# Odd cores on 256 tokens on every engine, and late weight blocks in two transfers of rows

**Profile.** The page is one execution under the profiler, slowest core; times in us unless marked ns, Lnnn a source line. Parts: engine busy times, 40 slices in busy tenths (PEclk is TensorE's granted clock), DMA queues, the critical chain, the costliest instruction groups (busy, mean ns, idle before and its releaser), DMA issues.

```text
span 921.0 us, 12499 instructions; the slowest of 8 cores (867.6 to 921.0 us)
## 1 busy us (share of the span) xinstructions
PE 834.3 (91%) x3718; PEld 624.2 (68%) x3718; DVE 722.2 (78%) x842; ACT 601.2 (65%) x771; POOL 63.2 (7%) x59
## 2 busy tenths in 40 slices
PE   8999999999999999997788999999999777777896
PEld 6887787788888888886656656656566445444554
DVE  4768789986776645677489999999999777787894
ACT  6735786545457632675387888888978667666783
POOL 0000234300000321000000000000000000000023
PEclk9999999999999999999778899999999999999998
DMA  8954443433343444599898999999999999999990
GB/s 262 328 183 171 151 165 142 138 137 138 137 138 138 142 173 125 174 320 333 306 327 281 311 332 342 336 339 334 338 334 333 334 339 336 340 332 354 425 375 23
DMA packets 34484, 236.43 MB, mean 257 GB/s; under 512 B 3824, under 2 KB 4080, under 8 KB 6512
## 3 DMA queue, kind: packets, MB, share of 16 engines
q1 hardware_dynamic: 34272, 235.07, 74.6%
q10 hardware_dynamic: 144, 0.52, 0.2%
HBM read 235.06 MB, written 0.52 MB: 256 GB/s over the span
## 4 chain that ended last, share of the span: by engine, by line
PE 48%; DVE 14%; issue 13%; SPq 9%; ACT 8%; DMA 7%; DVEq 0%; ACTq 0%; POOL 0%; POOLq 0%
SPq L557 9%; DVE lo L1032 8%; DMA raw<-in_w_down 7%; PE ps L1681 6%; PE ps L1683 6%; PE ps L1682 6%; ACT w_hi L620 5%; PE ps L1675 3%; PE ps L1677 3%; PE ps L1676 3%; PE ps L1895 2%; PE ps L1863 2%; DVE t L1107 2%; PE ps L1896 2%; PE ps L1864 2%
## 5 line engine op out<-in xcount | busy, mean ns | idle before, releaser
L1032 DVE TENSOR_TENSOR lo<-raw,w_hi 128x1024 fp32r<-128x1024 f32 x426 | 511.3, 1239 | 114.6 <-ACT w_hi L620 112.6
L620 ACT ACTIVATE w_hi<-raw 128x1024 fp32r<-128x1024 f32 x428 | 437.9, 1052 | 125.7 <-DMA raw<-in_w_down 46.3
L1895 PE MATMUL ps<-w_hi,a_stat 128*128 128x512 f32 x256 | 110.5, 432 | 37.1 <-DVE lo L1032 36.8
L1681 PE MATMUL ps<-u,w_hi 128*128 128x512 f32 x320 | 127.0, 397 | 2.3 <-DVE lo L1032 2.3
L1683 PE MATMUL ps<-u,lo 128*128 128x512 f32 x320 | 124.8, 390 | 0.0
L1682 PE MATMUL ps<-u,w_hi 128*128 128x512 f32 x320 | 124.7, 390 | 0.0
L1863 PE MATMUL ps<-w_hi,x_stat 128*128 128x512 f32 x256 | 111.1, 434 | 13.3 <-DVE lo L1032 11.4
L1895 PEld LDWEIGHTS ps<-w_hi,a_stat 128*128 128x128 f32 x256 | 48.4, 189 | 86.0 <-issue 79.9
L1864 PE MATMUL ps<-lo,x_stat 128*128 128x512 f32 x256 | 102.7, 401 | 0.0
L1896 PE MATMUL ps<-lo,a_stat 128*128 128x512 f32 x256 | 101.6, 397 | 0.0
L1863 PEld LDWEIGHTS ps<-w_hi,x_stat 128*128 128x128 f32 x256 | 49.3, 192 | 57.4 <-issue 50.7
(11 more groups left out here) (228 smaller groups left out, 992.5 us busy)
## 6 DMA issues: line engine op xcount, KB each, us to landing
raw<-in_w_up SPq DMA_DIRECT2D x64, 1024.0 KB, 14.5
raw<-in_w_down SPq DMA_DIRECT2D x64, 1024.0 KB, 33.2
raw<-in_w_in SPq DMA_DIRECT2D x54, 1024.0 KB, 5.4
raw<-in_w_out SPq DMA_DIRECT2D x16, 1024.0 KB, 10.2
raw<-in_w_pg SPq DMA_DIRECT2D x15, 1024.0 KB, 28.4
raw<-in_xT SPq DMA_DIRECT2D x3, 1024.0 KB, 17.4
raw<-in_xT SPq DMA_DIRECT2D x4, 256.0 KB, 6.6
raw<-in_w_in SPq DMA_DIRECT2D x4, 256.0 KB, 6.8
```

Source lines behind the costliest of these rows:

```text
L620: act.activation(w_hi[:, hf % STAGES, :], raw_half(hf), ACT.Copy).then_inc(w_hi_ready, 1)
L1032: v.tensor_tensor(lo_half(hf), raw, hi.bitcast(F32), ALU.subtract).then_inc(w_lo_ready, 1)
L1681: pe.matmul(out[:, whole], hi[:, w], u[:, k, 0, whole], start=first, stop=False)
L1895: pe.matmul(ps[:, bank, :], stat[:, k + i, :], hi[:, w], start=k + i == first, stop=False)
```

**Timings so far.**

| what | value |
|---|---|
| time, median of 3 | 921.75 us (921.72 to 922.48) |
| profiled execution, own time | 922.54 us |
| its span, slowest core (core 0) | 921.0 us |
| spans of even cores 0, 2, 4, 6 | 921.0, 920.1, 918.6, 917.8 us |
| spans of odd cores 1, 3, 5, 7 | 869.0, 872.1, 867.6, 868.3 us |
| core 0 busy: TensorE, VectorE, ScalarE | 834.3, 722.2, 601.2 us |
| moved by core 0 | 236.43 MB, mean 257 GB/s |
| core 0 from 350 to 400 us | DMA share 0.60, 190 GB/s |
| core 0 from 650 to 700 us | VectorE busy 46.85 of 50 us, 336 GB/s |
| core 1 from 750 to 800 us | VectorE busy 38.71 of 50 us, 341 GB/s |

**Task.**

```python
u = rmsnorm(h, g_mix)                                  # h: 512 tokens x 2048
z = u @ w_in                                           # all projections of the mixers
# 8 HGRN2 heads and 4 GLA heads: decayed recurrence over the tokens, per-head norm, gate
h = h + y @ w_out                                      # 2048 x 2048
m = rmsnorm(h, g_mlp) @ w_up                           # 2048 x 8192
h = h + jnp.square(jax.nn.relu(m)) @ w_down            # 8192 x 2048
gate = jax.nn.sigmoid(rmsnorm(h, g_ple) @ w_pg)        # 2048 x 2048
h = h + gate * (p @ w_pp)                              # 256 x 2048
out = rmsnorm(h, g_final)
```

**Change tried.**

`program(t0)` now holds the whole program of an engine and is emitted twice, with t0 = 0 for even and t0 = 256 for odd cores, behind a branch on the core's number. On odd cores every tile operation of the projections and of the recurrences, on all engines, takes tokens 256 to 511 alone. From the second group of W_up on, each weight block but the last two of the list is loaded in two transfers, cut at row 64 on even and at row 104 on odd cores. Near the end the fold of the last group of W_pg is moved into the middle of a raw product, its copy one step earlier, one square product five steps later, and GpSimd's second group of adds behind a late split.

```diff
+EVEN_ROWS, ODD_ROWS = 64, 104
-PG_STEPS = ((5, 9, 10, 12, 13, 17), (4, 8, 9, 11, 12, 15), (3, 7, 8, 8, 10, 12), (0, 2, 3, 4, 5, 8))
-PG_COPY = (3, 3, 3, 1)
+PG_STEPS = ((5, 9, 10, 12, 13, 17), (4, 8, 9, 11, 12, 20), (3, 7, 8, 8, 10, 12), (0, 2, 3, 4, 5, 8))
+PG_COPY = (3, 3, 3, 0)
...
+        n_shared = list(first for first, _ in items).index(H_UP + 2 * KT)
...
-            landings[slot] += n > 2
+            landings[slot] += (n > 2) + (n_shared <= n < len(items) - 2)
...
+                elif n >= n_shared:
+                    sp.dma_start(dst[0:cut, :], src[0:cut, :]).then_inc(landed[slot], 16)
+                    sp.dma_start(dst[cut:, :], src[cut:, :]).then_inc(landed[slot], 16)
                 else:
                     sp.dma_start(dst, src).then_inc(landed[slot], 16)
...
+            for n in range(n_code):
+                load(n, *items[n], P)
+            core = sp.partition_id()
+            with sp.If(core % 2 < 1):
+                loads(EVEN_ROWS)
+            with sp.Else():
+                loads(ODD_ROWS)
...
+            def program(t0):
+                toks, past, first_tile = slice(t0, S), slice(t0, HIST), t0 // P
...
-                act.activation(u[:, k, 0, :], rooms[slot_of[x_item[k // 4]]][:, k % 4 * S:(k % 4 + 1) * S],
+                    act.activation(u[:, k, 0, toks], rooms[slot_of[x_item[k // 4]]][:, k % 4 * S + t0:(k % 4 + 1) * S],
                                ACT.Identity, scale=col(C_MIX + k)).then_inc(u_hi_ready, 1)
...
-                    v.tensor_tensor(zt(j), ps[:, j, :], rs_u[:, :], ALU.mult).then_inc(z_evac, 1)
+                        v.tensor_tensor(zt(j, t0, S - t0), ps[:, j, toks], rs_u[:, toks], ALU.mult).then_inc(z_evac, 1)
...
-                v.scalar_tensor_tensor(t[:, s, 2, :], t[:, s, 0, :], 0.0, t[:, s, 1, :], ALU.min, ALU.subtract)\
+                    v.scalar_tensor_tensor(t[:, s, 2, toks], t[:, s, 0, toks], 0.0, t[:, s, 1, toks], ALU.min, ALU.subtract)\
                     .then_inc(gk_dve[s], 1)
...
-                for i in range(NT):
+                    for i in range(first_tile, NT):
                     mm = pe.transpose(ps[:, 7, i * P:(i + 1) * P], src(i), ident)
...
+                    if hf == H_ALL - 2:
+
+                        raw_product(hf, (0, 1))
+                        pe.wait_ge(g_min, PG_GROUPS - 2)
+                        fold_group(PG_GROUPS - 1, (PG_GROUPS - 1) % 2, 16, fold_rs[:, :])
+                        raw_product(hf, (2, 3))
...
+            core = pe.partition_id()
             with pe.If(core % 2 < 1):
-                projections(0)
+                program(0)
             with pe.Else():
-                projections(S - SHORT)
+                program(S - SHORT)
```

More of the change, by code:

```diff
@@ L507, in _, with load @@
             sp.dma_start(cols[:, :], io["cols"]).then_inc(cols_landed, 16)
-            for n, (first, what) in enumerate(items):
+            def load(n, first, what, cut):
                 slot = slot_of[n]
@@ L537, in _ @@
                     dst, src = what(dst)
[L538 to L542, removed]
+                if n < 2:
+                    return
+                if n == 2:
+                    x_dst, x_src = rooms[slot_of[0]], pieces(io["xT"][0], 4)
+                    w_dst, w_src = rooms[slot_of[1]], pieces(items[1][1](rooms[slot_of[1]])[1], 4)
                     own_src = pieces(src, 2)
@@ L561, in _, with loads @@
                     sp.dma_start(w_alpha[:, :], io["w_gla_gate"]).then_inc(wa_landed, 16)
+            def loads(cut):
+                for n, (first, what) in enumerate(items):
+                    if n >= n_code:
+                        load(n, first, what, cut)
+            for n in range(n_code):
[5 more added lines that the diff above has]
+                loads(ODD_ROWS)
             for b in range(2):
@@ L570, in _ @@
             pool.memset(scan_ones[:, :], 1.0).then_inc(ones_set, 1)
[L571 to L600, removed]
+            def program(t0):
+                toks, past, first_tile = slice(t0, S), slice(t0, HIST), t0 // P
+                pool.memset(z[:, :, t0:t0 + PAD], 0.0)
+                pool.memset(k_own[:, :, 0:OWN], 0.0)
+                pool.memset(A[:, :, :], 0.0).then_inc(init_pool, 1)
+                def gla_keys(j):
+                    s, n = j % 2, j // 2
+                    pool.wait_ge(gk_act[s], 8 * n + 4)
+                    pool.tensor_tensor(t[:, s, 0, toks], t[:, s, 0, toks], t[:, s, 2, toks], ALU.mult).then_inc(gk_pool[s], 1)
+                    if n:
+                        pool.wait_ge(b7_full, b7(f"kT{j - 2}") + 1)
+                    pool.memset(gla_turn[s][:, HIST:], 0.0)
+                    pool.wait_ge(gk_pool[s], 2 * n + 1)
+                    pool.tensor_copy(k_own[:, j, OWN:], t[:, s, 0, HIST:])
+                    pool.wait_ge(gk_act[s], 8 * n + 8)
+                    pool.tensor_tensor(gla_turn[s][:, past], t[:, s, 0, past], t[:, s, 3, past], ALU.mult)\
+                        .then_inc(gk_pool[s], 1)
+                for j in range(GLA_HEADS):
+                    gla_keys(j)
+                for G in range(2):
+                    for r in range(LEVEL_PAIRS):
+                        level_subs(pool, G, r)
+                        level_products(pool, G, r)
+                for c in range(PG_GROUPS - 1):
+                    if c == 1:
+                        pool.wait_ge(w_lo_ready, split(H_ALL - 3))
+                    if c < 2:
+                        pool.wait_ge(g_act, 4 * c + 4)
+                        pool.tensor_tensor(group(sig, c), group(sig, c), group(pp, c), ALU.mult).then_inc(g_add, 1)
+                    gate_add(pool, c)
+                    pool.tensor_tensor(group(sq, c), group(h, c), group(h, c), ALU.mult).then_inc(g_sq, 1)
@@ L609, in split_hi @@
                     for i in range(2):
                         w = slice(i * S, (i + 1) * S)
[L611 to L619, removed]
@@ L633, in own_hi @@
[L633 to L643, removed]
@@ L645, in ln_exp @@
[L645 to L675, removed]
@@ L678, in gla_key0 @@
[L678 to L699, removed]
-                act.wait_ge(b6_free, b6(f"alpha{j}") + 1)
-                soft(t[:, s, 1, :], t[:, s, 3, :], gk_act[s], 8 * n + 4)
@@ L741, in hg_key2 @@
-            def hg_key2(m):
-                s, n = m % 2, 7 * (m // 2)
-                act.wait_ge(hk_dve[s], 6 * (m // 2) + 5)
-                act.activation(t[:, s, 2, :], t[:, s, 2, :], ACT.Exp, scale=-1.0).then_inc(hk_act[s], 1)
-                act.activation(t[:, s, 3, 0:HIST], t[:, s, 0, 0:HIST], ACT.Exp).then_inc(hk_act[s], 1)
-            def gq_copy():
-                act.wait_ge(half_done, H_PAIR[0] + 16)
-                for i in range(2):
-                    act.activation(gq_lo[:, 2 * i:2 * i + 2, :],
-                                   ps[:, 4 + i, :].rearrange("q (a b) -> q a b", a=2)[:, :, GQ_N:2 * GQ_N],
-                                   ACT.Copy).then_inc(gq_act, 1)
@@ L766, in gate_sigmoid @@
-            def gate_sigmoid(n):
-                act.wait_ge(gate_dve, 3 * n + 1)
-                act.activation(gate_e[:, :, :], gate_e[:, :, :], ACT.Exp).then_inc(gate_act, 1)
-            def level_exp(G, r):
-                scale = 1.0 / GATE_NORM if G == 0 else 1.0
-                act.wait_ge(lv_made, 2 * (LEVEL_PAIRS * G + r) + 1)
-                for e in range(2):
-                    half = 1 << (2 * r + e)
-                    d = flat(decay[:, e, :, :]).rearrange("q (n c) -> q n c", c=2 * half)
-                    act.activation(d[:, :, 0:half], d[:, :, 0:half], ACT.Exp, scale=-scale)
-                    last = act.activation(d[:, :, half:], d[:, :, half:], ACT.Exp, scale=scale)
-                last.then_inc(lv_exp, 1)
@@ L780, in query_exp @@
-            def query_exp(G):
-                for i in range(2):
-                    act.wait_ge(hk_dve[i] if G else gk_dve[i], 12 * G if G else 16)
-                if G:
-                    act.wait_ge(b6_full, b6(f"out{G}") + 1)
-                act.activation(q_exp[:, :, :], b_own[:, :, :], ACT.Exp,
-                               scale=1.0 / GATE_NORM if G == 0 else 1.0).then_inc(q_expd, 1)
-            def state_out(n):
-                bank, full, freed, at_ = (7, b7_full, b7_free, b7) if n == 3 else (6, b6_full, b6_free, b6)
-                act.wait_ge(full, at_(f"state{n}") + 1)
-                if n:
-                    act.wait_ge(b6_full, b6(f"out{n - 1}") + 1)
-                act.activation(state[:, :], ps[:, bank, :], ACT.Copy).then_inc(freed, 1)
@@ L905, in zf_copy @@
-            def zf_copy(n, bank, done):
-                act.wait_ge(half_done, done)
-                act.wait_ge(folded, 4 * n)
-                for c in (0, 2):
-                    act.activation(zf[:, c * S:(c + 1) * S], ps[:, bank + c, :], ACT.Copy).then_inc(zf_act, 1)
-            def down_copy(c):
-                act.wait_ge(half_done, DOWN_END[c])
-                act.wait_ge(folded, 20)
```

(237 more changed lines are left out.)

2132 lines of the change are left out of this document (1132 added, 1000 removed).

**Effect.** Slower: a run takes 19.1% more time than it did.

| what | before | after |
|---|---|---|
| time, median | 922.12 us | 1101.0 us (1092.13 to 1111.01) |
| ratio after to before | | 1.191, 95% interval 1.183 to 1.199 |
| profiled execution, own time | 922.54 us | 1111.01 us |
| its span, slowest core | 921.0 us (core 0) | 1109.0 us (core 6) |
| spans of cores 0 and 1 | 921.0, 869.0 us | 1091.3, 1024.4 us |

The kernel is slower by 19%; I had forecast 897 us. The ratio goes by the three shorter executions; the profiled one, at 1111.01 us, is 1.7% above the fastest of the four. These lines are of the page after, core 6. They answer to the slices shown of before, with the granted TensorE clock, the queues and the chain that ended last added; a slice is now 27.7 us.

What follows compares the result with a forecast made beforehand. Even cores set the time, bound late by loads at about 675 GB/s shared per pair. 921 - 17 (balance) - 12 (head start) = 892, plus 5 for imperfect balance: 897 us, range 886 to 916.

Steps and rivals of the forecast that it cites:

- The doubled transfers and the new tail: Two transfers a weight block and the rearranged end of the kernel: worth a microsecond at most.
- two neighbours share what they can load late in the kernel: Cores 0 and 1 from 750 us: sharing about 675 GB/s, core 0 rising from 339 to 404 once core 1's loads stop.
- the 404 that I read: Core 0's GB/s once core 1's loads stop near 850 us, taken for 20 us, then 357 for 30.
- Head start of the odd cores: Odd cores, with half the token work on VectorE, leave the projections 20 to 30 us earlier; 12 us to a balanced pair.
- equal shares: Case that the cut leaves the pair's shares equal: only the head start counts, some 4 to 5 us, giving 917 us.
- The uneven cut as a throttle at 0.8: 104 and 24 rows on odd cores: some engines get ten rows for eight; the pair splits near 375 and 300 GB/s.
- The strongest way to slower: Uneven cut halves odd cores' loads: about 93 MB at 200 GB/s from 550 us, ending near 1035 us; slower given 0.09.
- The gain of a pair whose two cores end together: Core 0's 18.6 MB loaded alone, spread over both cores, takes 28 us in place of 46: about 17 us.
- the 1035: Forecast end in us of the odd cores' loads, about 93 MB at 200 GB/s from 550 us.

**Why the prediction was wrong.**

The main cause: from W_up's second group on, even cores load each block as one transfer into partitions 0 to 63 and one into 64 to 127, and with such transfers core 0 moved 218 to 243 GB/s, beside a loading neighbour and beside an idle one. Whole blocks gave it 334 to 343 GB/s beside a neighbour at the same rate and about 424 alone. From 500 us on it had about 133 MB to load (235 MB less the 102 MB of its stretches up to there), and these took it some 570 us at a mean of 234 GB/s; before, about 135 MB took it 396 us. The same kernel with whole blocks took 908.1 us in place of 1101, and the old kernel with only the halves put in took 1100 and 1119 us in its two executions.

That it is the partitions written, and not the count of transfers or the memory rows read, is shown by one run: with as many 64-row transfers reading the same way, but writing every second partition, the kernel took 908.4 us and core 0 was back at 337 GB/s beside its neighbour and 424 alone. How partitions are joined to the write paths no run here shows directly. The Trainium skill (SBUF — State Buffer, Door 1: The DMA port swizzle) says that partitions 0 to 63 reach 8 of 16 ports and 64 to 127 the other 8, with about 218 GB/s as the limit of such a transfer, and (the same page of the Trainium skill, "Can I just issue two DMAs to hit both halves?") that two transfers on both halves gained 6% over one; the 218 to 243 GB/s of core 0 here agree roughly, while an odd core with halves alone, at 238 to 292 GB/s, went further over that limit than 6%. The Trainium skill also says there that only one transfer spanning all 128 partitions reaches all ports. If that is read as 128 rows in one transfer, the run into every second partition, at 424 GB/s with 64 rows a transfer, differs, and the measurement decides.

Step by step:

- "The doubled transfers and the new tail should be worth a microsecond at most." This is the step that failed. I priced the even cores' cut by the number of transfers alone and asked of the rows only how they divide over engines; that the partitions written could set the rate I put at nothing. With both cuts the kernel takes 193 us more than with whole blocks (1101 against 908.1 us), and the slowest cores are even ones. The number of transfers, which I had in mind, cost nothing (908.4 against 908.1 us).
- That two neighbours share what they can load late in the kernel, and that one whose neighbour has stopped is faster: right. Before, core 0 moved 339 GB/s beside core 1, and 421 to 427 in the 40 us after core 1's loads had stopped (the 404 that I read covers 10 us in which core 1 still loaded). Where the even core loads whole blocks every run bears this out; with halves it gained nothing from an idle neighbour (234 GB/s).
- Head start of the odd cores, from halving their token work: right in kind, too small in size. I estimated 20 to 30 us; on core 1 the last evacuation of the projections started 50 us sooner (281.8 against 332.1 us). VectorE's busy time on core 1 fell by 53 us over the kernel (719.2 to 666.4 with whole blocks) and ScalarE's by 39 (599.7 to 560.8); which of them set the pace was not tried. For equal shares I had 917 us; whole blocks with the head start gave 908. Two of my sizes were low there: core 1's loads ended some 55 us sooner (794 against 849 us) and not 25, and alone core 0 gained 84 GB/s (424 against 340) and not 65. That is 4.6 MB, or 14 us at 340 GB/s, as measured.
- The uneven cut as a throttle at 0.8, with the pair at 375 and 300 GB/s: half right. With the even cores uncut and the odd ones cut at 104 and 24 rows, an even core moved 365 to 412 GB/s and ended at 880 us, so bandwidth is handed over as forecast. The odd core fell to 195 GB/s at first and 234 on the mean, and not to 300; the odd cores ended at 990 to 1034 us, and the kernel took 1028 us. The DMA share of 0.82 fits 13 of 16 engines. The Trainium skill (DMA: Bandwidth & Descriptors, Why a DMA increments its semaphore by 16 and not by 1) says that a transfer takes the largest number of engines up to 16 that divides its rows, which is 13 for 104 rows and 12 for 24; the trace agrees with the 13. It agrees with the 12 too, if each engine that takes part adds one small packet to a transfer: core 1 has 4976 packets under 512 B in the changed kernel, 3824 with whole blocks and 5872 with halves, so over the 128 cut blocks halves add 16 a block and the uneven cut adds 9, which is 13 + 12 - 16. Why the odd core lost still more was not tried apart; its engines spent about 560 ns on a row of 8 KB, as under the halves, and 312 with whole blocks alone (estimates from share and GB/s). The partitions that the transfer of 24 rows writes are a candidate, not a shown cause.
- The strongest way to slower: I named loads at 200 GB/s, near 1035 us, but on the odd cores. With the odd cut alone the kernel took 1028 us. That the number came so near is in part luck: the odd core moved 234 GB/s on the mean and not 200, but from 400 us on and not from 550. In the change itself this was hidden by the even cores' larger loss, which I had not thought of.
- The gain of a pair whose two cores end together (17 us, and 12 more from the head start), of which the forecast was made: no run here balanced the pair, so no run shows these terms. In the sums, 404 GB/s for 20 us and 357 for 30 are 18.8 MB and not 18.6, and 46 less 28 us is 18 and not 17. 93 MB at 200 GB/s from 550 us end at 1015 us; the 1035 holds 20 us more, about what core 1 had before between its last load and its end (849 to 869 us), which I did not say.

**What to carry to other kernels.**

A load that keeps the DMA engines busy is not yet a load at full rate: look at GB/s beside the share, and at a stretch in which the neighbour is idle. Cutting a 128-partition load into partitions 0 to 63 and 64 to 127 took core 0 from 424 to about 234 GB/s with an idle neighbour; if a load must be cut, cut it so that each piece is spread over all partitions (every second one cost nothing). When one core of a pair is to yield bandwidth, measure its rate under the throttle alone first: 104 and 24 rows gave 193 to 287 GB/s, 234 on the mean, where about 300 were wanted.

**What the runs showed of the hardware.**

- A transfer's rate depends on which partitions it writes, at equal packets and equal source rows: 234 GB/s into halves, 424 into every second partition, both with an idle neighbour. The DMA share read 1.02 in the slow case and 1.01 in the fast one, so the share does not tell them apart.
- Two neighbours loading whole blocks move about 667 to 685 GB/s together (332 to 343 each), and one alone 421 to 427. With one of them held at 258 GB/s the other took 404 (750 to 800 us), and with one at 210 the other took 421 (800 to 840 us), as if alone.
- Halving the tokens of a 128x512 operation to 128x256 on VectorE took it from 681 to 415 ns, not to half.
